# Attention of an encoder block: each key block taken only for the query blocks it reaches, in a new order

### What is the reference?

```python
slopes = exp2(-8.0 * arange(1, 9) / 8)                    # 1/2, 1/4, ... 1/256
dist = abs(q_pos[:, None] - k_pos[None, :])
s = einsum('bqhcd,bkhcd->bhcqk', q_blk, k) * 64 ** -0.5
p = softmax(s - slopes[:, None, None] * dist, axis=-1)
w = p[:, :, 0] - lam * p[:, :, 1]
o = einsum('bhqk,bkhd->bqhd', w, v)                       # then RMS norm per head, gain
```

### Which lines change?

Within a tile, each step computes, exponentiates and accumulates only the query blocks that lie within the reach of its key block; the first two steps of a category take the category's whole span of query blocks. The order of the key blocks within a category becomes nearest first, and in "diag" the two middle ones come first. The way out of a category works on its span alone; where the "hi" span does not begin at column 0, the part of the "diag" result in front of it is copied.

```diff
+def query_range(n, t, kb):
+    return 128 * max(0, kb - 4 * t - n), 128 * min(4, kb - 4 * t + n + 1)
...
                     cats = [("hi", list(range(4 * t + 4, min(32, 4 * t + 4 + n)))),
-                            ("diag", list(range(4 * t, 4 * t + 4))),
-                            ("lo", list(range(max(0, 4 * t - n), 4 * t)))]
+                            ("diag", [4 * t + 1, 4 * t + 2, 4 * t, 4 * t + 3]),
+                            ("lo", list(range(4 * t - 1, max(0, 4 * t - n) - 1, -1)))]
...
+                        span = query_range(n, t, kbs[0])
...
+                                q=span if ki < 2 else query_range(n, t, kb), span=span,
...
-                        ins = h.matmul(out=psum[:, 2 * sl + c, :],
+                        ins = h.matmul(out=psum[:, 2 * sl + c, q0:q1],
...
-                                       rhs=QT[c * 64:(c + 1) * 64, hh, t * 512:(t + 1) * 512],
+                                       rhs=QT[c * 64:(c + 1) * 64, hh, t * 512 + q0:t * 512 + q1],
...
-                    ins = h.matmul(out=psum[:, bank, :], lhsT=V[:, it["kb"], it["hh"], :],
-                                   rhs=E[:, c * 512:(c + 1) * 512], start=it["first"], stop=it["last"],
+                    ins = h.matmul(out=psum[:, bank, q0:q1], lhsT=V[:, it["kb"], it["hh"], :],
+                                   rhs=E[:, c * 512 + q0:c * 512 + q1], start=it["first"], stop=it["last"],
...
-                        ins = h.matmul(out=psum[r:r + 32, 6, :], lhsT=ones32,
-                                       rhs=src[:, (j % 2) * 512:(j % 2 + 1) * 512],
+                        ins = h.matmul(out=psum[r:r + 32, 6, s0:s1], lhsT=ones32,
+                                       rhs=src[:, (j % 2) * 512 + s0:(j % 2) * 512 + s1],
...
-                    E = Et[it["step"] % 6]
-                    s_in = psum[:, 2 * sl:2 * sl + 2, :].rearrange("p a b -> p (a b)")
+                    E = Et[it["step"] % 6].rearrange("p (a b) -> p a b", a=2)[:, :, q0:q1]
+                    s_in = psum[:, 2 * sl:2 * sl + 2, q0:q1]
...
-                    out=psum[:, 2 * sl:2 * sl + 2, :],
-                    in0=tabs[:, w0:w0 + 512].unsqueeze(1).to_broadcast([128, 2, 512]),
+                    out=psum[:, 2 * sl:2 * sl + 2, q0:q1],
+                    in0=tabs[:, w0:w0 + q1 - q0].unsqueeze(1).to_broadcast([128, 2, q1 - q0]),
...
-                        ins = h.tensor_tensor(out=A[:, c, :], in0=psum[:, bank, :], in1=f[:, 1, :], op=ALU.mult)
+                        ins = h.tensor_tensor(out=A[:, c, s0:s1], in0=psum[:, bank, s0:s1], in1=f[:, 1, s0:s1],
+                                              op=ALU.mult)
...
-                        ins = h.tensor_tensor(out=A[:, c, :], in0=psum[:, bank, :], in1=A[:, c, :], op=ALU.add)
+                        a0 = query_range(reach(it["h"]), it["t"], 4 * it["t"] + 4)[0]
+                        if a0 > 0:
+                            own.inc(h.tensor_copy(out=A[:, c, 0:a0], in_=psum[:, bank, 0:a0]))
+                        ins = h.tensor_tensor(out=A[:, c, a0:512], in0=psum[:, bank, a0:512], in1=A[:, c, a0:512],
+                                              op=ALU.add)
...
-                        ins = h.tensor_tensor(out=tmp[:, c, :], in0=psum[:, bank, :], in1=f[:, 0, :], op=ALU.mult)
+                        ins = h.tensor_tensor(out=tmp[:, c, s0:s1], in0=psum[:, bank, s0:s1], in1=f[:, 0, s0:s1],
+                                              op=ALU.mult)
```

More of the change, by code:

```diff
@@ L458, in build_nc @@
         sums_of = {}
+        range_of = {it["step"]: it["q"] for it in items if it["kind"] == "st"}
         for it in items:
@@ L550, in front @@
                     hh, kb, t = it["hh"], it["kb"], it["t"]
+                    q0, q1 = it["q"]
                     for c in range(2):
-                        ins = h.matmul(out=psum[:, 2 * sl + c, :],
+                        ins = h.matmul(out=psum[:, 2 * sl + c, q0:q1],
                                        lhsT=KT[c * 64:(c + 1) * 64, hh, kb * 128:(kb + 1) * 128],
-                                       rhs=QT[c * 64:(c + 1) * 64, hh, t * 512:(t + 1) * 512],
+                                       rhs=QT[c * 64:(c + 1) * 64, hh, t * 512 + q0:t * 512 + q1],
                                        start=True, stop=True)
@@ L592, in back @@
                         src = Et[(it["step"] - it["sums"] + 1 + j // 2) % 6]
+                        s0, s1 = range_of[it["step"] - it["sums"] + 1 + j // 2]
                         r = 32 * (j % 4)
-                        ins = h.matmul(out=psum[r:r + 32, 6, :], lhsT=ones32,
-                                       rhs=src[:, (j % 2) * 512:(j % 2 + 1) * 512],
+                        ins = h.matmul(out=psum[r:r + 32, 6, s0:s1], lhsT=ones32,
+                                       rhs=src[:, (j % 2) * 512 + s0:(j % 2) * 512 + s1],
                                        start=it["sums_first"] and j < 4,
@@ L962, in bias @@
                 sl = n % 2
-                w0 = T_TW + 384 - 128 * (it["kb"] - 4 * it["t"])
+                q0, q1 = it["q"]
+                w0 = T_TW + 384 - 128 * (it["kb"] - 4 * it["t"]) + q0
                 e.wait_ge(sfull[sl], n // 2 + 1)
                 h.scalar_tensor_tensor(
-                    out=psum[:, 2 * sl:2 * sl + 2, :],
-                    in0=tabs[:, w0:w0 + 512].unsqueeze(1).to_broadcast([128, 2, 512]),
-                    scalar=-SLOPES[it["h"]] / SCALE, in1=psum[:, 2 * sl:2 * sl + 2, :], op0=ALU.mult,
+                    out=psum[:, 2 * sl:2 * sl + 2, q0:q1],
+                    in0=tabs[:, w0:w0 + q1 - q0].unsqueeze(1).to_broadcast([128, 2, q1 - q0]),
+                    scalar=-SLOPES[it["h"]] / SCALE, in1=psum[:, 2 * sl:2 * sl + 2, q0:q1], op0=ALU.mult,
                     op1=ALU.add).then_inc(sbias, 1)
@@ L974, in category_out @@
                 A = acc[it["tile"] % 2]
+                s0, s1 = it["span"]
                 for c in range(3):
@@ L992, in category_out @@
                 if it["cname"] == "lo":
-                    own.inc(h.tensor_tensor(out=A[:, 2, :], in0=A[:, 2, :], in1=tmp[:, 2, :], op=ALU.add))
+                    own.inc(h.tensor_tensor(out=A[:, 2, s0:s1], in0=A[:, 2, s0:s1], in1=tmp[:, 2, s0:s1], op=ALU.add))
                     mine()
@@ L1007, in category_out @@
                 if it["cname"] == "lo":
-                    own.inc(h.tensor_tensor(out=A[:, 0:2, :], in0=A[:, 0:2, :], in1=tmp[:, 0:2, :], op=ALU.add))
+                    own.inc(h.tensor_tensor(out=A[:, 0:2, s0:s1], in0=A[:, 0:2, s0:s1], in1=tmp[:, 0:2, s0:s1],
+                                            op=ALU.add))
                     mine()
```

### What does the profiler show before the change?

One profiled execution on the slowest core, in us unless ns is written; L12 is line 12 of the kernel. 1 busy time (PEld: TensorE's weight loads), 2 busy tenths in 40 slices (PEclk: granted clock), 3 DMA queues, 4 the chain that ended last, 5 costly groups with the idle time before them and its releaser, 6 DMA issues.

```text
span 4535.2 us, 54935 instructions; the slowest of 8 cores (4492.8 to 4535.2 us)
## 1 busy us (share of the span) xinstructions
PE 4261.0 (94%) x21700; PEld 1896.5 (42%) x21700; DVE 1418.8 (31%) x1871; ACT 1376.0 (30%) x1660; POOL 141.3 (3%) x271
## 2 busy tenths in 40 slices
PE   7899999998987799999999999989999999999995
PEld 3433433343332244445444444434444544444442
DVE  0033323234345452223521212355122451122225
ACT  1377777777765411112000001021110210101011
POOL 0000000000000000000000000000000000000000
PEclk9999999999998999999999999999999999999997
DMA  7711231123220454375444444465536644444432
GB/s 128 124 40 36 49 65 40 40 59 69 42 41 9 90 132 75 68 153 97 98 77 79 80 75 75 90 166 117 109 75 125 117 84 79 79 75 75 76 74 93
DMA packets 53017, 371.13 MB, mean 82 GB/s; under 512 B 6176, under 2 KB 10528, under 8 KB 14752
## 3 DMA queue, kind: packets, MB, share of 16 engines
q0 software_dynamic: 38448, 313.02, 38.0%
q1 hardware_dynamic: 14320, 54.60, 3.5%
HBM read 659.62 MB, written 20.97 MB: 150 GB/s over the span
## 4 chain that ended last, share of the span: by engine, by line
PE 82%; DVE 5%; DMA 5%; issue 4%; ACT 3%; DVEq 0%; POOL 0%; ACTq 0%; SPq 0%; POOLq 0%
PE ps L639 22%; PE ps L650 20%; PE ps L701 9%; PE ps L512 6%; PE ps L582 6%; PE ps L552 4%; PE ps L508 4%; PE ps L718 3%; PE ps L709 2%; DMA sb_arena<-wall 2%; PE ps L689 2%; PE ps L594 2%; DMA sb_arena<-wqkv 1%; ACT sb_arena L817 1%; PE ps L489 1%
## 5 line engine op out<-in xcount | busy, mean ns | idle before, releaser
L639 PE MATMUL ps<-sb_arena 128*128 128x512 bf16 x4864 | 1061.4, 381 | 25.9 <-DMA sb_arena<-wall 22.1
L650 PE MATMUL ps<-sb_arena 128*128 128x512 bf16 x4096 | 885.7, 379 | 5.9 <-DVE sb_arena L1058 5.9
L639 PEld LDWEIGHTS ps<-sb_arena 128*128 128x128 bf16 x4864 | 477.3, 98 | 608.4 <-issue 41.5
L817 ACT ACTIVATE sb_arena<-ps,sb_arena 128x1024 bf16<-128x1024 f32 x630 | 669.7, 1112 | 153.0 <-PE ps L552 127.6
L650 PEld LDWEIGHTS ps<-sb_arena 128*128 128x128 bf16 x4096 | 400.5, 98 | 489.1 <-issue 6.8
L868 ACT ACTIVATE sb_arena<-ps 128x512 f32<-128x512 f32 x256 | 152.9, 597 | 1386.3 <-PE ps L650 1383.4
L701 PE MATMUL ps<-sb_arena 128*128 128x512 bf16 x2048 | 453.3, 379 | 0.9 <-DVE sb_arena L1105 0.9
L582 PE MATMUL ps<-sb_arena 128*128 128x512 bf16 x1516 | 407.1, 385 | 7.7 <-DVE sb_arena L983 6.9
L1066 DVE TENSOR_TENSOR sb_arena<-sb_arena 128x512 bf16<-128x512 f32 x256 | 176.9, 692 | 656.3 <-ACT sb_arena L868 656.3
L1088 DVE TENSOR_TENSOR sb_arena<-sb_arena,ps 128x512 f32<-128x512 f32 x256 | 175.7, 686 | 601.1 <-PE ps L639 580.4
L512 PE MATMUL ps<-sb_arena 128*128 128x512 bf16 (+1 forms) x1344 | 327.1, 382 | 12.4 <-DMA sb_arena<-xt 6.7
(11 more groups left out here) (94 smaller groups left out, 2466.6 us busy)
## 6 DMA issues: line engine op xcount, KB each, us to landing
sb_arena<-wall POOLq DMA_DIRECT2D x224, 1024.0 KB, 8.4
sb_arena<-xt POOLq DMA_DIRECT2D x30, 2048.0 KB, 13.4
sb_arena<-xr SPq DMA_DIRECT2D x16, 1024.0 KB, 19.5
out<-sb_arena SPq DMA_DIRECT2D x16, 1024.0 KB, 4.4
sb_arena<-wqkv POOLq DMA_DIRECT2D x3, 3072.0 KB, 22.8
at_scratch<-sb_arena SPq DMA_DIRECT2D x32, 128.0 KB, 1.8
sb_arena<-at_scratch SPq DMA_DIRECT2D x2, 2048.0 KB, 19.2
sb_arena<-ln_g SPq DMA_DIRECT2D x4, 1024.0 KB, 15.1
```

What stands on the lines that cost most here:

```text
L639: ins = h.matmul(out=psum[:, bank, :], lhsT=x_of(bi, hf * 8 + c), rhs=w[:, c, :], start=(hf == 0 and c == 0), stop=(hf == 1 and c == 7))
L650: ins = h.matmul(out=psum[:, bank, :], lhsT=w[:, c, (f % 2) * 128:(f % 2 + 1) * 128], rhs=xT[:, s, c, :], start=(c == 0), stop=(c == 15))
L817: ins = h.activation(out=E, in_=s_in, func=AF.Exp, bias=tabs[:, col:col + 1], scale=SCALE)
```

### How fast was the old version?

| what | before |
|---|---|
| time, median of 3 (us) | 4534.29 (4530.18 to 4584.72) |
| profiled execution (us) | 4536.74 |
| its span on the slowest core, core 1 (us) | 4535.2 |
| spans of the 8 cores (us) | 4492.8 to 4535.2 |
| mean granted TensorE clock, by core | 0.979 to 0.983 |
| busy: PE, PEld, DVE, ACT, POOL (us) | 4261.0, 1896.5, 1418.8, 1376.0, 141.3 |
| TensorE's share of the chain that ended last | 82% |

### Faster or slower?

Run time stayed within half a per cent, down by 0.41%.

| what | before | after |
|---|---|---|
| median of 20 runs (us) | 4617.9 (from 4528.3) | 4518.4 (from 4511.7) |
| ratio, after to before | 1 | 0.9959 (0.9940 to 0.9978) |
| profiled execution (us) | 4536.74 | 4516.01 |
| spans of the 8 cores (us) | 4492.8 to 4535.2 | 4478.7 to 4514.5 |
| busy PE, PEld, DVE, ACT (us) | 4261.0, 1896.5, 1418.8, 1376.0 | 4211.6, 1897.0, 1408.9, 1347.7 |

The medians are not comparable, as in some executions one die or both run at a lower TensorE clock and take up to 700 us longer; the ratio leaves those out. It makes the change worth about 19 us, 0.4% (10 to 27 us).

What follows compares the result with a forecast made beforehand. It took heads 2 and 3 as bound by TensorE and heads 0 and 1 by a chain from score matmul through bias and exponential to values: 4534 - 11 - 11 = 4512 us, with 4496 to 4529 us 8 times in 10.

Steps and rivals of the forecast that it cites:

- the first term: Heads 2 and 3, taken as bound by TensorE: 60 cut query blocks at 0.19 us each take 11 us off.
- 11 from heads 0 and 1: Heads 0 and 1, bound by a chain and no engine: about half the ScalarE and VectorE savings shortens them, taken as 11 us.
- 60 blocks of 0.19 us each: Cut blocks in heads 2 and 3, 24 and 36; each saves TensorE about 0.19 us in value, score and sum matmuls.
- the 305 of the forecast: Time of heads 2 and 3 in us, of which TensorE is busy 281, with the last pair's projections in between.
- The way to the other side: Heads 0 and 1: TensorE idles more, granted clock falls from 0.91 to about 0.80, matmuls grow by 26 us; 4556 us total.
- ScalarE's 18 us: Exponentials of heads 0 and 1: 71 cut blocks at 0.26 us each take 18 us off ScalarE's work.
- VectorE's 11 us: Head 0 only: halved evictions and adds save some 10 us, narrower biases 2, and 12 extra copies give back about 1.
- The price of 0.26 us a block: ScalarE: a cut block takes 256 columns from an exponential, priced from rows of 1,024 and 512 columns 518 ns apart.
- The extra copies: VectorE in head 0: 12 extra copies were to give back about 1 us of its savings.
- No instruction disappears, and the second phase keeps its length: Instructions only get narrower; the second phase, on TensorE with streamed weights, starts earlier by the saved time at unchanged length.

### Why the prediction came near in its sum and failed in its terms

The stages named here are heads 2, 3, 0 and 1 of the attention, in this order, each from ScalarE's first instruction for the head to that of the next. Time at half clock is the part of a stage in which the profile grants TensorE 1.2 and not 2.4 GHz.

The main cause of the measured outcome: TensorE, ScalarE and in head 0 VectorE work on 131 query blocks fewer in heads 3 to 0, and the four stages in which these lie fell from 523.5 to 510.3 us (median of the cores) out of a profiled execution of 4,537, with a timed ratio of 0.9959 (0.9940 to 0.9978). With the new order alone they took 523.9 us, so the 13 us come from the widths. What the ratio shows beyond them (it gives 19 us, 10 to 27) is not resolved.

- **The forecast of 4512 us, 22 less, as 11 from heads 2 and 3 and 11 from heads 0 and 1.** The median was 4518.4, and by the ratio the change is worth some 19 us. The stages gave 4.4 and 8.8 us, by the medians. Direction and order of size were right; the first term was 2.5 times too large. That the sum lies so near the timed 19 us is in part luck, as the stages show only 13 of them.
- **The step that failed: heads 2 and 3 are bound by TensorE, so that 60 blocks of 0.19 us each, 11 us, come off their time.** The price was right: on cores with as much time at half clock as before, TensorE was busy 7.4 us less in head 2 and 4.8 us less in head 3, 12.2 us for 60 blocks or 0.20 each. What was wrong is that all of it comes off the time, and that the clock stays as it is: the two heads became 4.4 us shorter.
  - TensorE's waits grew by 3.4 us in head 2 and by 1.2 us in head 3, so that at an equal clock the heads went from 127.7 to 123.7 and from 176.0 to 172.4 us, 7.6 us in all. In head 2 most of the growth is the wait for VectorE to free the PSUM banks at the end of a category (6.9 to 9.1 us). TensorE alone doesn't bind head 2: with the matmuls back at full width, and the exponentials narrow, it took 125.2 us on the core with the same time at half clock, 2.5 of the 4.0 us. Head 3 it binds more closely: with full matmuls the gain there was gone (176.0 us), and at a clock of 0.81 the stage took 13% longer. Yet narrow matmuls alone gave it 2.0 us at full clock and not 3.6. The 24 us in which TensorE was not busy in the 305 of the forecast were a sign that something else holds the heads up too.
  - The clock took another 3.2 us back. The changed kernel lost 3.4 us more at half clock in head 3 on seven of eight cores and took 174.1 there; in head 2 the median core had 13.7 us at half clock and took 125.2. So 4.4 us are left.
  - Where the narrow steps stand just ahead of the steps of the tile's own key blocks in head 3's last tile, saved matmul time turned into a wait of 0.67 us for an exponential. Moving the narrow steps away from there won 0.2 us in head 3 and nothing in head 2, so the place is a small part.
- **The way to the other side: the clock falls over heads 0 and 1 and costs up to 26 us.** The fall came, the price did not. Over the four stages the time at half clock rose from 56.3 to 75.1 us, in head 0 from 34.1 to 44.4, and yet head 0 became 4.5 us shorter. What the fall cost there is not known, as no run holds the clock: with TensorE at full width two cores with 30.7 and 37.5 us at half clock took 88.6 and 91.5 us, while with the narrow steps of heads 2 and 3 moved to the middle 37.5 and 44.4 us went with 88.5 and 88.8. It was paid in heads 2 and 3 too, which I had taken for safe. The 4556 us named for this way don't add up either: 26 us on 4512 are 4538. The Trainium skill, "TensorE: Matmul & The Clock Gate", section "HAM oscillation — how this bites in real kernels", describes a kernel in which the wait for a DMA between two groups of matmuls throttles TensorE, so that the next group starts at half rate. One core's trace has the same sequence with waits for an exponential: four value matmuls took 1.03 us before two waits of 1.05 and 0.74 us and 1.68 us after them. Another core of the same execution had the same two waits and took 1.03 us before and after, so the waits alone don't decide it.
- **Heads 0 and 1: ScalarE's 18 us and VectorE's 11 us, about half on the path.** Half of 29 is 14.5; the 11 us taken are 38%. ScalarE's busy time fell by 7.6 + 7.3 = 15 us, VectorE's by 8.2 us in head 0, and the stages by 8.8 us, 38% of 23. So the share fitted, but both terms were too large, and the share had no reason given. The price of 0.26 us a block came from comparing an exponential with bias to a plain copy; like with like it is 0.21. The extra copies cost 12 x (417 + 413 - 684) ns = 1.8 us, not 1. Which part is on the path the forecast did not say: with VectorE alone put back to full width head 0 lost 3.9 of its 4.5 us (2.4 on cores with equal time at half clock), and with TensorE alone put back it lost none, at 12 us less of half clock.
- **No instruction disappears, and the second phase keeps its length.** Both hold: 21,700 weight loads in both, and 2979.4 and 2975.7 us in the second phase, within the 8 us by which it differs between kernels that share it.

The gains do not add. Narrow matmuls alone gave 2.9 us, narrow exponentials alone 1.7, both together 8.2, all three engines 13.2, and all but the matmuls 4.1. Part of this is the clock, as narrow matmuls alone had the most time at half clock (78.5 us); in head 3, where it can be taken out, matmuls alone give 2.0 us, exponentials alone none and both 3.6. That two or three engines hand a tile round, and that one that gets faster alone waits for the next, fits this, but is argued. What narrow evictions would give in head 0 without narrow exponentials was not run. Nor does any run hold the clock, so that what the clock takes back is read from cores with more and less of it.

### What carries over to other kernels?

A busy share of 92% is not a bound: ask what the engine waits for in the rest, and expect saved work to turn into more of that wait (here 4.6 of 12.2 us). Price saved matmul work at the granted clock the stage will have afterwards, not at the one it has: it may lose in half-clock stretches what the narrower matmuls save, and cores of the same kernel that differ by one such stretch (here 172.4 and 174.1 us) give its price for nothing. Compare variants on cores with equal time at half clock; for narrow exponentials alone in head 2 the medians over the cores showed 0.8 us, cores with equal time at half clock 2.5. Try a cut on all engines of a chain together: matmuls alone or exponentials alone brought 2.9 and 1.7 us of 13.2. Take a price per column from two widths of the same instruction.

### What did the runs show of the hardware that was not expected?

- Within an execution the cores of a pair mostly differ by some 30 us (4483.5 and 4516.2 us on cores 1 and 0 in one run after the change), and which of the two is slow changes between executions. The difference lies in the second phase: 2960 to 2974 us on some cores, 2983 to 2988 on the others, before the change and after. The cause is not known. Heads 7 and 5, which had no stretch at half clock, agree to 0.1 us between cores.
- In head 3 after the change a value matmul of 128 columns was followed by the next after 56 ns, one of 256 columns after 109 ns and one of 512 columns after 216 ns, each with weights of its own: here the width is all that counts. From the start of a 128-row value matmul of 512 columns to the next pair of 64-row score matmuls it was 311 ns, 95 more. The Trainium skill, "TensorEngine Tiling (Array Packing)", section "Key Properties", has TensorE drain where the tiling mode changes. The 95 ns are in line with that; that they are the drain, no run here shows.
- A stretch of 3.4 us at half clock cost head 3 1.7 us before the change (177.7 against 176.0 us) and after it.
